# Seven unit places and eight high-part places in a weight-streaming decoder layer

### Which function is being tuned?

```python
h = layer_norm(h, ln_in_w, ln_in_b)
proj = u @ w_in                       # 2048 x 18448
cb, cc, cx, q, k, v, g, a1, ga, gb = jnp.split(proj, idx, axis=-1)
conv_out, conv_new = short_conv(cc * cx, conv_state, conv_w)
y_a = cb * conv_out
gk = jax.nn.log_sigmoid((a1 @ w_a2 + b_a2)) / GATE_NORM
o, gla_new = gla_sequence(q * GLA_DK ** -0.5, k, v, gk, gla_state, n_lead)
o = o * lax.rsqrt(jnp.mean(jnp.square(o), axis=-1, keepdims=True) + EPS) * gn_w
y_b = o * jax.nn.silu(g)
m = jax.nn.sigmoid(ga) * y_a + jax.nn.sigmoid(gb) * y_b
h = layer_norm(ALPHA * h + m @ w_o, ln1_w, ln1_b)
f = jnp.square(jax.nn.relu(h @ w1)) @ w2          # 2048 x 8192, 8192 x 2048
h = layer_norm(ALPHA * h + f, ln2_w, ln2_b)
```

### Which lines change?

`raw` and `w_lo` have seven places of a unit each for eight, `w_hi` has eight places of half a unit for six, and `AHEAD`, worked out from `PARTS`, is three units for two. Nothing else changes.

```diff
-PLACES = 8
-PARTS = 6
+PLACES = 7
+PARTS = 8
 AHEAD = PARTS // 2 - 1
```

### What does the profiler show before the change?

One profiled execution on the slowest core, in us unless ns is written; L12 is line 12 of the kernel. 1 busy time (PEld: TensorE's weight loads), 2 busy tenths in 40 slices (PEclk: granted clock), 3 DMA queues, 4 the chain that ended last, 5 costly groups with the idle time before them and its releaser, 6 DMA issues.

```text
span 929.0 us, 9753 instructions; the slowest of 8 cores (916.7 to 929.0 us)
## 1 busy us (share of the span) xinstructions
PE 815.8 (88%) x3502; PEld 511.7 (55%) x3502; DVE 653.2 (70%) x774; ACT 567.4 (61%) x677; POOL 50.8 (5%) x95
## 2 busy tenths in 40 slices
PE   6979898799999999899988869889888878888885
PEld 4646776587886856354555446445445434343442
DVE  5379499778879778787898767665555556555555
ACT  1478886956768878574777645555555545544442
POOL 3000000000000000010130001001111000000000
PEclk9989999899999999797999989999999999999998
DMA  8999898989999999999999999999999999999991
GB/s 270 345 344 328 275 293 285 314 282 302 307 314 323 338 346 333 299 304 317 327 327 344 344 332 339 345 341 332 345 341 344 333 342 343 337 337 345 344 331 43
DMA packets 42816, 295.78 MB, mean 318 GB/s; under 512 B 4901, under 2 KB 5686, under 8 KB 7824
## 3 DMA queue, kind: packets, MB, share of 16 engines
q1 hardware_dynamic: 41248, 290.24, 93.8%
q0 software_dynamic: 1520, 4.92, 1.6%
HBM read 292.45 MB, written 2.69 MB: 318 GB/s over the span
## 4 chain that ended last, share of the span: by engine, by line
DMA 36%; PE 33%; DVE 18%; ACT 8%; issue 4%; SPq 1%; ACTq 0%; DVEq 0%
DMA raw<-in_w 36%; DVE w_lo L1077 13%; PE dbank L598 8%; PE dbank L599 8%; ACT w_hi L853 4%; PE tbank L716 2%; PE dbank L656 2%; PE dbank L595 2%; PE dbank L657 2%; PE dbank L658 2%; PE g L695 1%; PE g L802 1%; PE g L698 1%; ACT y_all L1011 1%; PE g L693 1%
## 5 line engine op out<-in xcount | busy, mean ns | idle before, releaser
L1077 DVE TENSOR_TENSOR w_lo<-raw,w_hi 128x1024 fp32r<-128x1024 f32 x468 | 547.8, 1220 | 226.2 <-ACT w_hi L853 223.1
L853 ACT ACTIVATE w_hi<-raw 128x1024 fp32r<-128x1024 f32 x468 | 466.4, 1050 | 226.6 <-DMA raw<-in_w 170.3
L598 PE MATMUL dbank<-w_hi,act_s 128*102 128x512 f32 x576 | 247.7, 430 | 20.7 <-DVE w_lo L1077 20.1
L599 PE MATMUL dbank<-w_lo,act_s 128*102 128x512 f32 x576 | 233.2, 405 | 0.0
L598 PEld LDWEIGHTS dbank<-w_hi,act_s 128*102 128x102 f32 x576 | 98.8, 172 | 88.1 <-DVE w_lo L1077 36.4
L598 PE MATMUL dbank<-w_hi,big 128*102 128x512 f32 (+1 forms) x256 | 111.1, 434 | 28.6 <-DVE w_lo L1077 28.3
L599 PEld LDWEIGHTS dbank<-w_lo,act_s 128*102 128x102 f32 x576 | 99.4, 173 | 32.4 <-issue 3.3
L599 PE MATMUL dbank<-w_lo,big 128*102 128x512 f32 (+1 forms) x256 | 102.1, 399 | 0.0
L598 PEld LDWEIGHTS dbank<-w_hi,big 128*102 128x102 f32 (+1 forms) x256 | 43.0, 168 | 84.7 <-DVE w_lo L1077 52.5
L595 PE MATMUL dbank<-raw,act_s 128*102 128x512 f32 x192 | 87.0, 597 | 0.2 <-DMA raw<-in_w 0.2
L595 PE MATMUL dbank<-raw,big 128*102 128x512 f32 x128 | 57.5, 592 | 0.0
(11 more groups left out here) (248 smaller groups left out, 584.4 us busy)
## 6 DMA issues: line engine op xcount, KB each, us to landing
raw<-in_w SPq DMA_DIRECT2D x271, 1024.0 KB, 17.3
raw<-in_w_vs SPq DMA_DIRECT2D x2, 1024.0 KB, 8.6
z<-in_s POOLq DMA_DIRECT2D x4, 512.0 KB, 12.5
out_gla_s<-z POOLq DMA_DIRECT2D x4, 512.0 KB, 9.4
x_pre<-in_x_pre SPq DMA_DIRECT2D x4, 480.0 KB, 9.7
raw<-in_w SPq DMA_DIRECT2D x2, 512.0 KB, 17.6
x_own<-in_x_own SPq DMA_DIRECT2D x1, 304.0 KB, 2.8
out_y<-on SPq DMA_DIRECT2D x4, 72.0 KB, 1.7
```

The source lines that it names most:

```text
L598: nc.tensor.matmul(bank[0:n, :], tokens[:, kt, :], hi[:, cols], start=first, stop=False)
L599: ins = nc.tensor.matmul(bank[0:n, :], tokens[:, kt, :], lo[:, cols], start=False, stop=last)
L853: nc.scalar.activation(w_hi[:, p % PARTS, :], raw[:, n % PLACES, half, :], ACT.Copy).then_inc(hi_ready, 1)
L1077: tt(w_lo[:, n % PLACES, half, :], raw[:, n % PLACES, half, :], w_hi[:, p % PARTS, :].bitcast(F32), ALU.subtract)\
```

### What were the times without the change?

| | |
|---|---|
| measured | 929.7 us, median of 3 runs (928.95 to 932.26) |
| profiled execution | 930.8 us; span of its slowest core 929.0 us |
| TensorE / VectorE / ScalarE busy | 815.8 (88%) / 653.2 (70%) / 567.4 us (61%) |
| DMA | 295.78 MB, mean 318 GB/s over the span |
| chain that ended last, by engine | DMA 36%, PE 33%, DVE 18%, ACT 8% |

### Faster or slower?

New time over old: 1.0111, so slower.

The changed kernel took 941.0 us (median of 4 runs, 939.68 to 942.34) against 930.21 us before (928.95 to 932.26): a ratio of 1.0111, 95% interval 1.009 to 1.0132, so about 10.3 us slower. Every ratio is against the kernel before, timed beside the run. The ratios here leave disturbed runs out while the medians of some experiments hold them, so the ratios carry the argument.

What follows compares the result with a forecast made beforehand. The prediction took TensorE to set the pace between 93 and 480 us and transfers to bound the rest. Minus 5, plus 3.2, plus 3.5 made about 2 us slower: 932 us, between 922 and 942.

Steps and rivals of the forecast that it cites:

- The lost place costs one unit of lead, plus 3.2 us: Seventh place takes one unit from the lead with which transfers enter the stretch they bound, from about 480 us: plus 3.2 us.
- At the start one unit more ahead puts squares and the eviction behind a later landing, plus 3 to 4 us: At the start, ScalarE's first two squares come behind the 32.01 us split, the eviction behind one more landing: plus 3 to 4 us.
- It was not absorbed: Faster case: later waits absorb the start delay and some 9 us of low-part waits go, 924 us; chance of faster 0.23.
- Between 93 and 480 us a deeper look-ahead gives back half of TensorE's waits for low parts, minus 5 us: One more unit made ahead covers perhaps half of TensorE's 9.4 us of low-part waits between 116 and 372 us: minus 5 us.
- That TensorE sets the pace there: Between 93 and 480 us TensorE, not the transfers, was taken to set the kernel's pace.
- ScalarE's 22.5 us of waits for TensorE between 116 and 372 us stay: ScalarE's 22.5 us of waits stay, since with two more places and one more unit ahead it waits for the same half.
- Each turn waits for one more landing, but about 13 us of its 22 us round a transfer is still queued, so no transfers stand idle: After the start, turns wait one landing more, but seven places keep transfers queued about 13 us of 22: no idle transfers expected.
- the bound stretch: From about 480 us to the last landing, transfers bound the kernel at 3.16 us a unit; making parts further ahead helps nothing.

### Why was the prediction right in its direction, and where its sum was wrong?

A unit is 1 MB of weights; it lands in one of the places, and ScalarE and VectorE split it into a high and a low part some units ahead of TensorE. A slab's product is evicted by them, and TensorE then turns it, that is, works on the evicted rows. All engines follow one fixed plan, in its order.

The forecast was 932 us, in a range of 922 to 942, with slower as the likeliest; the changed kernel took 941.0 us against 930.2. Slower was forecast for reasons that held, but the sum was 9 us short, and that the time still lies in the range, 1 us from its end, is owed to the width of the range.

The main cause is the look-ahead of three units, on top of the lost place: with seven places and two ahead the kernel was 0.20% slower than before, with seven places and three ahead 1.11% slower. Its mechanism is program order. ScalarE and VectorE split a unit before they do the other steps of that place in the plan, so each such step waits for the landing of a unit one later. When only the eviction was moved ahead of the split, places and look-ahead left as changed, the kernel was 0.39% slower instead of 1.11%.

- *The lost place costs one unit of lead, plus 3.2 us.* Right in sign, and somewhat large: alone it cost 1.9 us (ratio 1.0020, 1.0005 to 1.0035).
- *At the start one unit more ahead puts squares and the eviction behind a later landing, plus 3 to 4 us.* Right as a mechanism, and sized too small: ScalarE stood 18.62 us for a landing instead of 9.87, all four squares came behind it, the first eviction came 4.6 us later, and with two ahead for the first 20 units alone 6.2 us came back (ratio 1.0044). It was not absorbed: the transfers of core 4 ran at 299 GB/s over the first 93 us instead of 322, and on the median core they stood idle for some 12.8 us up to 116 us instead of 5.4.
- *Between 93 and 480 us a deeper look-ahead gives back half of TensorE's waits for low parts, minus 5 us.* The mechanism is there, but its gain was mostly taken back. On the median core those waits fell between 116 and 372 us from 11.7 to 3.1 us, more than was forecast, but the waits for evictions, which the sum leaves out, rose from 0.5 to 9.6 us. The evictions made up 3.4 us between the 5th and the 16th, and only 1.0 us of that was left at the 22nd, at 365 us. That TensorE sets the pace there holds only in part. In the chain its products for a slab's unit are eight steps of 0.23 us, 1.86 us, against 3.16 us for the unit's transfer; but a unit of keys is 48 steps of 0.13 us, some 6.2 us, the products of the attention come on top, and the transfers' share is 0.96 (before, 116 to 372 us). No run separates the two bounds. The recorded busy share, 243.85 of those 256 us, does not decide it. The Trainium skill says in "Perfetto Trace Analysis", section "Identifying the Most-Contended Engine", that matmul busy time is no good measure of how near TensorE is to its limit, as matmuls are pipelined. This case's trace agrees: products that start 0.23 us apart are recorded with 0.40 us each, so they overlap in the record, and their busy time runs on across short gaps.
- *ScalarE's 22.5 us of waits for TensorE between 116 and 372 us stay.* About right: 20.1 us after, on the slowest core.
- *Each turn waits for one more landing, but about 13 us of its 22 us round a transfer is still queued, so no transfers stand idle.* This is the step that failed, and it was worth more than all the others: the sum has it at nothing, and the evictions fell 9.1 us behind between 365 and 487 us, of which 2.9 us came back later. It held in the even stretch from 510 us on, where loads in the chain of the slowest core landed 15.3 to 15.9 us after their issue, so about 12.5 us of them queued, core 4's transfers stayed at a share of 1.00 and 341 GB/s, and nothing was lost up to the end. It failed where the values are computed. There the turn itself is products for the sequences that free no place (9.2 us of them in the chain: 1.92 + 3.56 + 3.71). With seven places and three ahead, the eviction of a slab waits for a unit whose load was released only five units before the turn: 10.3 us of TensorE's work against 13.14 us for the load and 4.2 us for the parts and the eviction. So TensorE stood 7.0 us, and then did 9.2 us of products that free nothing; together that is longer than the units still to land could bridge. Core 4's transfers stood idle for 6.0 us between 395 and 455 us. On the median core they stood idle for 7.8 us between 372 and 510 us, for 2.7 before. Two units more, seven before the turn, was what eight places and two ahead had.

That the order is the cause, and does not only go with it, is shown by moving the eviction ahead of the split, with places and look-ahead as in the changed kernel: the ratio fell from 1.0111 to 1.0039, and the median core's transfers stood idle for 0.4 us between 372 and 510 us instead of 7.8. With two ahead from the value slabs on, instead of the new order, it was 1.6 us and a ratio of 1.0049. A part of the gain is not owed to the change: on the kernel before, the same move of the eviction gave 0.36%. With the eviction moved and two ahead for the first 20 units, seven places and otherwise three ahead took 0.9981 of the time before.

The parts do not add by themselves: two ahead at the start gave back 6.2 us and two ahead from the values on 5.8 us, 12.0 us together, but two ahead throughout only 8.5 us (1.0111 less 1.0020). The difference of 3.5 us may be what three ahead brings between them, but the four intervals together leave about as much doubt, and of the 3.4 us that the evictions made up by the 16th only 1.0 was left where the values begin. So this gain is not shown.

The other explanation, TensorE's granted clock, falls for the loss as a whole. It did drop, from between 0.958 and 0.972 on the cores before to between 0.930 and 0.957 after. But with the eviction moved and two ahead at the start it was still 0.933 to 0.954 and the kernel was as fast as before. At the turns of the values the clock does lengthen the products, from 4.7 to 9.2 us, but it did so in both kernels, 29.0 us over the four turns before and 29.3 after.

What stays open is what three ahead would cost with eight places, how the 1.9 us of the seventh place divide, and why the core's clock is lower with three ahead; none of them was tried.

In the bound stretch a transfer of 1 MB every 3.1 us is 340 GB/s, before and after alike. The Trainium skill, "HBM Reference", section "Specifications (TRN2)", gives about 358 GB/s as the share of one core when both of a pair stream; the 336 to 341 GB/s of the cores of the two traces lie near that, in the stretch from 510 to 900 us, and taking one place away did not move their median by 1 GB/s.

### What carries over to other kernels?

A look-ahead in an engine that works in program order is also a delay for all other work of that engine: each further unit made ahead puts every eviction that follows behind one more landing. It removes one wait and makes another, so both belong in the sum: here 8.6 us of waits for low parts went and 9.1 us of waits for evictions came. Count the lead from the load's release to the step that waits for it, in units of the consumer. It is places less look-ahead, and one more here, since the turn comes one unit after the eviction: seven units with eight places and two ahead, five with seven and three. So trading one place for one unit of look-ahead costs two units of lead, and what must cover the load is the fastest stretch of the consumer, not its mean. Where depth is wanted, first put the step that others wait for ahead of the one that prepares the future.

### What did the runs show of the hardware?

A lower granted clock came with three ahead and did not cost what one would fear: with the eviction moved and two ahead at the start the cores had 0.933 to 0.954 of it, instead of 0.958 to 0.972 before, and the kernel took 0.9981 of the time. That fits with products of 1.86 us for a slab's unit when a unit arrives every 3.1 us, but what lowers the clock was not tried. And one place fewer under way left the rate of the transfers as it was: in the bound stretch the chain has 15.3 to 15.9 us from issue to landing instead of 18.6 to 19.6, at 339 to 341 GB/s on the cores before and 336 to 341 after. A recorded matmul is no measure of its cost here: 0.40 us each in the record, 0.23 us from one to the next at the higher level of the clock and 0.43 us at the lower.
